# Decoder layer on eight cores: memory-output projection joined with its norm by tiles, and the feed-forward in one pass over 2064 rows

## The chip, the cores and the metric

The kernel runs on all 8 cores of one Trainium2 chip. Each core works on its own prompt (2048 rows) and on 16 of the 128 sample rows; the cores exchange nothing. Every core has a tensor engine (PE, with its weight loads as PEld), a vector engine (VectorE, DVE), a scalar engine (ScalarE, ACT), GpSimd (POOL) and SyncE (SP). The metric is the time on the device in microseconds (us) of the slowest core, as a median of runs.

## What is computed

One step of a hybrid decoder layer for prompt and sample rows: a mixer of convolution and gated DeltaNet, cross-attention into 256 memory tokens, a SwiGLU feed-forward, and a final norm. The part that the change touches is this:

```python
def rms_norm(x, g, eps=1e-6):
    xf = x.astype(jnp.float32)
    y = xf * lax.rsqrt(jnp.mean(xf * xf, axis=-1, keepdims=True) + eps)
    return (y * g.astype(jnp.float32)).astype(x.dtype)

def swiglu(h, w_gate, w_up, w_down):
    return (jax.nn.silu(h @ w_gate) * (h @ w_up)) @ w_down
...
    x = x + memory_attend(rms_norm(x, norm_mem_q), mem_k, mem_v, w_mq, w_mo)
    x = x + swiglu(rms_norm(x, norm_ffn), w_gate, w_up, w_down)
...
    y_prompt = rms_norm(xp, norm_f)
    y_sample = rms_norm(xs, norm_f)
```

`memory_attend` ends in a product with `w_mo` (1024 x 1024). The model width is 1024, the feed-forward width 2816.

## The kernel before

The program is written by hand for each engine, in stages with a barrier of all five engines between them (`barrier(e, k)`). Inside a stage the engines meet through semaphores: `up` counts a finished step, `on` waits for one. Matmul operands are bf16, sums stand in eight PSUM banks `ps[0]` to `ps[7]` of 512 f32 columns. The residual `x1` holds all 2064 rows of a core in SBUF, as 16 tiles of 128 rows and one of 16 (`NT` = 16, the tile `t` = 16 is the sample tile).

The last three pieces of the program are these.

*Projection* (`pe_mo`, `dve_mo`, behind barrier 8). POOL loads `w_mo` in 16 requests. For each tile PE runs two groups of eight matmuls (`mm8`, lines 348 to 351), one for each half of 512 columns, into two pairs of banks in turn, and VectorE adds each half to `x1`. The input is `aoT`, which is the buffer `hT`. ScalarE and SP have nothing to do.

*Feed-forward* (`pe_ffn` and its counterparts, behind barrier 9). It runs in two halves of the rows, `th` = 0 with 8 tiles and `th` = 1 with 9. For each half:

1. Norm. `norm_act`, `norm_dve` and `norm_pe` square (ScalarE), take the mean (VectorE), the root (ScalarE), reciprocal and scale (VectorE) of each tile, PE transposes it in eight pieces of 128 columns and ScalarE and VectorE in turn copy it to `hT4`. PE starts on the feed-forward only when all tiles of the half are there (`normed`).
2. Twice (`fh` = 0, 1: the feed-forward width is cut into 2 x 1408): gate and up products for 11 pieces of 128 feed-forward columns, in blocks of 512 rows, with a third block of 16 rows (the sample tile) in `th` = 1. Each block takes `mm8` for gate and `mm8` for up. ScalarE takes the Silu of gate into `sgf` once both are done, VectorE multiplies it with up into `aT`. Block `q` uses bank pair `q % 2`, so PE waits for VectorE's product of block `q - 2`. Then the down product: for each half of the output columns and each tile 11 matmuls into one of four banks, which VectorE adds to `x1`.
3. Final norm of the half, tile by tile: ScalarE squares tile `t` only behind VectorE's scale of tile `t - 1`; SP stores each tile when it is scaled.

Weights come through POOL's queue in requests of 128 rows, with a cast from f32 to bf16: `wg` and `wu` in groups of 256 columns (8 requests each, two buffers, so that a group is loaded once the group before the last is used up), `wdn` in two halves of 11 requests, behind the third and the fifth group. Both halves of the rows load all weights again.

## Time and profile before

| | us |
|---|---|
| median of 3 runs | 2648.82 (2647.37 to 2650.32) |
| profiled execution: span of the slowest core (core 2) | 2645.4 |
| spans of the eight cores | 2627.8 to 2645.4 |
| PE busy with matmuls | 1688.4 (64%) |
| VectorE busy | 951.9 (36%) |
| ScalarE busy | 661.7 (25%) |
| POOL busy | 390.5 (15%) |

The profiled execution's own time outside the span is not shown; its span lies 3.4 us under the median of the runs. The page lists busy times over the whole span, and these are averages over stages that differ much, so the trace is read in stretches: the table of windows gives, for a stretch, how long each engine was busy, the granted TensorE clock as a share of 2.4 GHz and the share and rate of the DMA engines. The timeline gives instructions one after another, with the idle time before an instruction and what ended it. Matmuls overlap, so the busy time of a group holds one end of the pipeline.

### The profile page before, as it was taken

To read this page: it belongs to the slowest core of one execution; us is meant where nothing else is said; L and a number is where in the kernel's file an instruction comes from. 1 tells how busy PE (TensorE), PEld (TensorE's weight loads), DVE (VectorE), ACT (ScalarE), POOL (GpSimd) and SP (SyncE) were. 2 spreads that over 40 slices of the span, in tenths; PEclk is the share of its full clock that TensorE was granted. 3 is DMA by queue.
4 is the path that set the end of the run, shared out by engine and by line. 5 is a ranking of instruction groups with operands and counts; after the bars stand their busy time and mean duration, and the time that the engine had idled before them with its cause. 6 is when DMAs were issued, how large, how long until landed. Compare 5 with 4: busy or idle time off the path is not lost.

```text
span 2645.4 us, 28423 instructions; the slowest of 8 cores (2627.8 to 2645.4 us)
## 1 busy us (share of the span) xinstructions
PE 1688.4 (64%) x9552; PEld 982.2 (37%) x9552; DVE 951.9 (36%) x2224; ACT 661.7 (25%) x1436; POOL 390.5 (15%) x663
## 2 busy tenths in 40 slices
PE   1787647787555555555663964344477999478984
PEld 1343212334444444454232453333343444234442
DVE  3212345552555555523224085322213121421213
ACT  3211356753333333310014352000002101221012
POOL 1000010000111111100111000000012728035240
PEclk9999768997555556655786975555577999789997
DMA  7200021000000000024564003222223849137261
GB/s 169 54 0 1 1 41 17 1 1 6 1 1 1 1 1 1 1 67 117 131 128 72 1 1 128 95 96 95 96 32 48 101 47 113 66 42 91 25 76 65
DMA packets 133309, 134.25 MB, mean 51 GB/s; under 512 B 22158, under 2 KB 115982, under 8 KB 133135
## 3 DMA queue, kind: packets, MB, share of 16 engines
q0 software_dynamic: 87552, 51.44, 15.8%
q1 hardware_dynamic: 45615, 81.01, 9.4%
q8 instruction: 79, 1.29, 0.2%
q14 instruction: 63, 0.52, 0.1%
HBM read 168.57 MB, written 16.37 MB: 70 GB/s over the span
## 4 chain that ended last, share of the span: by engine, by line
PE 48%; DVE 17%; ACT 10%; issue 10%; DMA 10%; POOL 3%; SPq 1%; DVEq 0%; ACTq 0%; POOLq 0%
PE ps L350 20%; PE ps L2093 6%; PE ps L573 5%; PE ps L1943 4%; DMA Kt_as<-cmk 3%; PE ps L351 3%; PE ps L1162 2%; ACT Y_d L1171 2%; DVE prod_as L1889 2%; DMA xin_b<-x_p 1%; DVE nxn_m L413 1%; PE ps L1045 1%; DMA ndel_s<-Sn_ds 1%; ACT sfl_q L819 1%; ACT sfl_q L815 1%
## 5 line engine op out<-in xcount | busy, mean ns | idle before, releaser
L1943 PE MATMUL ps<-pS_as,Vt_as 128*128 128x1 f32 x512 | 111.3, 352 | 163.1 <-ACT pS_as L1951 163.1
L350 PE MATMUL ps<-hT_f,wg_f 128*128 128x512 bf16 (+1 forms) x770 | 158.4, 343 | 32.0 <-DVE aT_f L2141 26.3
L1943 PEld LDWEIGHTS ps<-pS_as,Vt_as 128*128 128x128 f32 x512 | 110.4, 332 | 164.1 <-issue 164.1
L2141 DVE TENSOR_TENSOR aT_f<-ps,sgf_f 128x512 bf16<-128x512 f32 (+1 forms) x110 | 62.6, 586 | 295.3 <-ACT sgf_f L2110 295.3
L2093 PE MATMUL ps<-wdn_f,aT_f 128*128 128x512 bf16 (+1 forms) x748 | 162.7, 379 | 6.6 <-DVE aT_f L2141 6.6
L438 PE MATMUL ps<-idb_m,nxn_m 128*128 128x128 bf16 (+1 forms) x424 | 51.7, 298 | 171.4 <-DVE nrs_m L408 82.2
L355 POOL DMA_DIRECT2D wg_f<-w_gate x192 | 102.5, 606 | 365.0 <-PE ps L351 294.8
L350 PE MATMUL ps<-hT_f,wu_f 128*128 128x512 bf16 (+1 forms) x770 | 156.0, 339 | 0.0
L350 PE MATMUL ps<-hT_m,wsl_m 128*128 128x512 bf16 (+2 forms) x742 | 155.2, 350 | 0.0
L2110 ACT ACTIVATE sgf_f<-ps 128x512 f32<-128x512 f32 (+1 forms) x110 | 54.2, 513 | 370.1 <-PE ps L351 370.1
L573 PE MATMUL ps<-upad_bu,diag_b 128*128 128x512 bf16 x496 | 117.1, 401 | 26.5 <-DVE diag_b L686 26.5
L438 PEld LDWEIGHTS ps<-idb_m,nxn_m 128*128 128x128 bf16 (+1 forms) x424 | 39.6, 135 | 184.7 <-issue 184.7
L2093 PEld LDWEIGHTS ps<-wdn_f,aT_f 128*128 128x128 bf16 (+1 forms) x748 | 72.1, 97 | 96.4 <-issue 10.2
L1889 DVE TENSOR_TENSOR prod_as<-ps,Kt_as 128x512 f32<-128x512 f32 x64 | 41.2, 685 | 185.0 <-DMA Kt_as<-cmk 183.5
L1162 PE MATMUL ps<-PT_d,Y_d 128*128 128x128 bf16 x320 | 44.1, 286 | 99.3 <-ACT Y_d L1171 94.1
L350 PEld LDWEIGHTS ps<-hT_f,wg_f 128*128 128x128 bf16 x770 | 66.2, 98 | 109.3 <-issue 39.1
L355 POOL DMA_DIRECT2D wu_f<-w_up x192 | 104.1, 676 | 0.0
L350 PEld LDWEIGHTS ps<-hT_f,wu_f 128*128 128x128 bf16 x770 | 66.3, 98 | 74.8 <-issue 3.8
L355 POOL DMA_DIRECT2D wsl_m<-w_in x56 | 29.7, 600 | 415.1 <-SPq L359 274.2
L2150 DVE TENSOR_TENSOR x_x<-ps,x_x 128x512 f32<-128x512 f32 (+1 forms) x68 | 47.0, 691 | 120.0 <-PE ps L2093 120.0
L1124 POOL TENSOR_TENSOR EBoff_d<-E_d,cst_m 128x512 bf16<-128x512 f32 x16 | 27.8, 1740 | 421.1 <-DVE E_d L1097 421.1
L350 PEld LDWEIGHTS ps<-hT_m,wsl_m 128*128 128x128 bf16 (+1 forms) x742 | 63.1, 101 | 68.3 <-issue 15.6
(339 smaller groups left out, 3194.2 us busy)
## 6 DMA issues: line engine op xcount, KB each, us to landing
Vt_as<-cmv SPq DMA_DIRECT2D x32, 512.0 KB, 4.4
Kt_as<-cmk SPq DMA_DIRECT2D x32, 512.0 KB, 6.1
wdn_f<-w_down POOLq DMA_DIRECT2D x88, 128.0 KB, 5.9
wg_f<-w_gate POOLq DMA_DIRECT2D x160, 64.0 KB, 2.9
wu_f<-w_up POOLq DMA_DIRECT2D x160, 64.0 KB, 3.3
xin_b<-x_p SPq DMA_DIRECT2D x16, 512.0 KB, 4.4
S_ds<-sdel SPq DMA_DIRECT2D x32, 256.0 KB, 3.1
xr_o<-x_p SPq DMA_DIRECT2D x16, 512.0 KB, 3.4
```

What stands on the lines that cost most here:

```text
L350: pe.e.matmul(out, lhsT=lhs(kc), rhs=rhs(kc), start=(kc == 0), stop=False)
L351: return pe.e.matmul(out, lhsT=lhs(7), rhs=rhs(7), start=False, stop=True)
L355: pool.e.dma_start(out=dst[:, k, 0:ncols], in_=wd[r0 + k * 128:r0 + (k + 1) * 128, c0:c0 + ncols]).then_inc(*up16(sem, *step))
L438: ins = pe.e.transpose(out=psb[j % 2][:, kc * 128:kc * 128 + n], in_=nxn[j % 3][:n, kc * 128:(kc + 1) * 128], identity=idb[:n, :n])
L573: ins = pe.e.matmul(ps[4 + g % 2][:, 0:n], lhsT=diag[:, j, :], rhs=rhs, start=(j == 0), stop=(j == 30))
L1162: ins = pe.e.matmul(ps[5][:, HS[h]], lhsT=Y[nx][:, HS[h]], rhs=PT[cur][:, HS[h]], start=True, stop=True)
L1171: act.e.activation(out=Y[m % 2][:], in_=ps[6][:, :], func=AF.Copy).then_inc(*up("act_d", "Y", t, m))
L1889: ins = dve.e.tensor_tensor(out=prod[:, hs], in0=ps[3 + half][:, :], in1=Kt[k % 2][:, hs], op=ALU.mult)
L1943: ins = pe.e.matmul(ps[7][:, c:c + 1], lhsT=Vt[s % 3][:, mt, c * 128:(c + 1) * 128], rhs=pS[:, mt, h:h + 1], start=(mt == 0), stop=(mt == 1))
L2093: ins = pe.e.matmul(ps[4 + r % 4][:n, :], lhsT=aT[:, k, ti * 128:ti * 128 + n], rhs=wdn[half][:, k, :], start=(k == 0), stop=(k == 10))
L2110: act.e.activation(out=sgf[q % 2][:, 0:n], in_=ps[(q % 2) * 2][:, 0:n], func=AF.Silu).then_inc(*up("act_f", "sg", q))
L2141: dve.e.tensor_tensor(out=aT[:, gi * 2 + cc, t0:t0 + n], in0=ps[(q % 2) * 2 + 1][:, 0:n], in1=sgf[q % 2][:, 0:n], op=ALU.mult).then_inc(*u ...
```

## The change

Four things are done.

The projection and the norm of the feed-forward become one loop over tiles, behind barrier 8: PE runs the projection of tile `step` and then transposes tile `step - 3`; ScalarE squares tile `step`, takes the root of `step - 1` and copies `step - 3`; VectorE adds tile `step`, takes the mean of `step - 1`, scales `step - 2` and copies `step - 3`. The projection's sums use six banks, the transposes two. The norm is written in place into `hT`, for all 17 tiles. The gain is loaded by SP in this stage. The helpers of the norm are taken out of `norm_act`, `norm_dve` and `norm_pe` as functions of their own; the other norms do as before.

The feed-forward then runs once over all 2064 rows, in five blocks of 416, 416, 416, 416 and 400 rows, with three bank pairs and three `sgf` buffers; ScalarE waits for the gate half alone. The down product runs tile by tile, with both halves of the columns of a tile in a row, in two banks.

The final norm runs inside the last down loop: VectorE adds tile `t`, then finishes tile `t - 1`.

Each weight is loaded once, with one request for all 8 (or 11) pieces of 128 rows in place of 8 (or 11). The two halves of `wdn` stand behind the third and fourth group. These loads still begin behind barrier 9.

```diff
-    B = Alloc(nc, mXe, None, "mo")
-    wmo = [B.t([128, 8, 512], BF16, "wmo%d" % i) for i in range(2)]
-    B = Alloc(nc, off_hT, off_cT, "f1")
-    TH = 1024
-    hT4 = B.t([128, 8, TH + NS], BF16, "hT4")
+    hT3 = hT
+    B = Alloc(nc, off_cT, mX, "f2")
     wg = [B.t([128, 8, 256], BF16, "wg%d" % i) for i in range(2)]
     wu = [B.t([128, 8, 256], BF16, "wu%d" % i) for i in range(2)]
-    B = Alloc(nc, off_cT, mX, "f2")
-    gF = B.t([128, 1024], F32, "gF")
-    sgf = [B.t([128, 512], F32, "sgf%d" % i) for i in range(2)]
-    fs = B.t([128, 8], F32, "fs")
     B = Alloc(nc, mXe, None, "f3")
-    aT = B.t([128, 11, TH + NS], BF16, "aT")
+    wmo = [B.t([128, 8, 512], BF16, "wmo%d" % i) for i in range(2)]
+    B = Alloc(nc, mXe, None, "f4")
+    aT = B.t([128, 11, TT], BF16, "aT")
     wdn = [B.t([128, 11, 512], BF16, "wdn%d" % i) for i in range(2)]
+    sgf = [B.t([128, 416], F32, "sgf%d" % i) for i in range(3)]
+    fs = [B.t([128, 8], F32, "fs%d" % i) for i in range(2)]
+    gF = gam
...
-    J1, JKV, J2, J3 = 0, 17, 19, (36, 44)
+    J1, JKV, J2, J3 = 0, 17, 19, 36
...
+    def sp_mo(sp):
+        sp.e.dma_start(out=gam[:], in_=pr_d[:, PR_GFFN:PR_GFFN + 1024]).then_inc(*up16("gam", 3))
...
     def pe_mo(pe):
...
-        for t in range(NT + 1):
-            n, c0 = rows(t), t * 128
-            if t >= 2:
-                pe.wait_ge(*on("dve_mo", "x1", t - 2))
-            for half in range(2):
-                mm8(pe, ps[(t % 2) * 2 + half][:n, :], lambda kc: aoT[:, kc, c0:c0 + n],
-                    lambda kc: wmo[half][:, kc, :]).then_inc(*up("pe_mo", "mm", t, half))
+        for step in range(NT + 4):
+            t = step
+            if t <= NT:
+                n, c0 = rows(t), t * 128
+                if t >= 3:
+                    pe.wait_ge(*on("dve_mo", "x1", t - 3))
+                for half in range(2):
+                    mm8(pe, ps[2 + (t % 3) * 2 + half][:n, :], lambda kc: aoT[:, kc, c0:c0 + n],
+                        lambda kc: wmo[half][:, kc, :]).then_inc(*up("pe_mo", "mm", t, half))
+            t = step - 3
+            if t >= 0:
+                norm_transpose(pe, J3 + t, rows(t))
+    def act_mo(act):
+        for step in range(NT + 4):
+            t = step
+            if t <= NT:
+                act.wait_ge(*on("dve_mo", "x1", t))
+                norm_square(act, J3 + t, x1[:rows(t), t, :], rows(t))
+            t = step - 1
+            if 0 <= t <= NT:
+                norm_root(act, J3 + t, rows(t))
+            t = step - 3
+            if t >= 0 and (J3 + t) % 2 == 0:
+                act.wait_ge(*on("pe_mo", "mm", min(t + 3, NT), 1))
+                norm_evict_act(act, J3 + t, rows(t), t * 128, hT3)
 
     def dve_mo(dve):
...
+            t = step - 1
+            if 0 <= t <= NT:
+                norm_mean(dve, J3 + t, rows(t))
+            t = step - 2
+            if 0 <= t <= NT:
+                if t == 0:
+                    dve.wait_ge(*on("gam", 3))
+                norm_scale(dve, J3 + t, x1[:rows(t), t, :], rows(t))
+            t = step - 3
+            if t >= 0 and (J3 + t) % 2 == 1:
+                dve.wait_ge(*on("pe_mo", "mm", min(t + 3, NT), 1))
+                norm_evict_dve(dve, J3 + t, rows(t), t * 128, hT3)
+    FB = [(i * 416, 416) for i in range(4)] + [(1664, 400)]
+    NF = 110
+    def fq(q):
+        f, bi = (q % 55) // 5, q % 5
+        return q // 55, f, FB[bi][0], FB[bi][1]
+    def fgroup(q):
+        fh, f, _, _ = fq(q)
+        return fh * 6 + f // 2, f % 2
+    def pe_gate_up(pe, q):
+        fh, f, t0, n = fq(q)
+        g, cc = fgroup(q)
+        pe.wait_ge(*on("gu%d" % (g % 2), g))
+        if q >= 3:
+            pe.wait_ge(*on("dve_f", "a", q - 3))
+        b = 2 * (q % 3)
+        mm8(pe, ps[b][:, 0:n], lambda kc: wg[g % 2][:, kc, cc * 128:(cc + 1) * 128],
+            lambda kc: hT3[:, kc, t0:t0 + n]).then_inc(*up("pe_f", "g", q))
+        mm8(pe, ps[b + 1][:, 0:n], lambda kc: wu[g % 2][:, kc, cc * 128:(cc + 1) * 128],
+            lambda kc: hT3[:, kc, t0:t0 + n]).then_inc(*up("pe_f", "u", q))
+    def act_gate(act, q):
+        n = fq(q)[3]
+        act.wait_ge(*on("pe_f", "g", q))
+        if q >= 3:
+            act.wait_ge(*on("dve_f", "a", q - 3))
+        act.e.activation(out=sgf[q % 3][:, 0:n], in_=ps[2 * (q % 3)][:, 0:n],
+                         func=AF.Silu).then_inc(*up("act_f", "sg", q))
+    def dve_up(dve, q):
+        fh, f, t0, n = fq(q)
+        if q >= 55:
+            dve.wait_ge(*on("pe_f", "dn", 0, NT, 1))
+        dve.wait_ge(*on("act_f", "sg", q))
+        dve.wait_ge(*on("pe_f", "u", q))
+        dve.e.tensor_tensor(out=aT[:, f, t0:t0 + n], in0=ps[2 * (q % 3) + 1][:, 0:n], in1=sgf[q % 3][:, 0:n],
+                            op=ALU.mult).then_inc(*up("dve_f", "a", q))
+    def pe_down(pe, fh, t):
+        n = rows(t)
+        for half in range(2):
+            if (fh, t) != (0, 0):
+                pe.wait_ge(*on("dve_f", "x", *((fh, t - 1, half) if t else (0, NT, half))))
+            for k in range(11):
+                ins = pe.e.matmul(ps[6 + half][:n, :], lhsT=aT[:, k, t * 128:t * 128 + n],
+                                  rhs=wdn[half][:, k, :], start=(k == 0), stop=(k == 10))
+            ins.then_inc(*up("pe_f", "dn", fh, t, half))
+    def dve_down(dve, fh, t):
+        n = rows(t)
+        for half in range(2):
+            hs = slice(half * 512, (half + 1) * 512)
+            dve.wait_ge(*on("pe_f", "dn", fh, t, half))
+            dve.e.tensor_tensor(out=x1[:n, t, hs], in0=ps[6 + half][:n, :], in1=x1[:n, t, hs],
+                                op=ALU.add).then_inc(*up("dve_f", "x", fh, t, half))
+    def pool_ffn(pool):
+        for g in range(12):
+            fh, gi = g // 6, g % 6
+            c0, nc_ = fh * 1408 + gi * 256, 256 if gi < 5 else 128
+            if g >= 2:
+                fq_, gi_ = (g - 2) // 6, (g - 2) % 6
+                pool.wait_ge(*on("pe_f", "u", fq_ * 55 + min(gi_ * 2 + 2, 11) * 5 - 1))
+            sem = "gu%d" % (g % 2)
+            pool.e.dma_start(out=wg[g % 2][:, :, 0:nc_],
+                             in_=w_gate[:, c0:c0 + nc_].rearrange("(k p) c -> p k c", p=128)).then_inc(
+                *up16(sem, "g", g))
+            pool.e.dma_start(out=wu[g % 2][:, :, 0:nc_],
+                             in_=w_up[:, c0:c0 + nc_].rearrange("(k p) c -> p k c", p=128)).then_inc(
+                *up16(sem, g))
+            if gi == 2 or gi == 3:
+                half = gi - 2
+                if fh == 1:
+                    pool.wait_ge(*on("pe_f", "dn", 0, NT, half))
+                pool.e.dma_start(out=wdn[half][:, :, :],
+                                 in_=w_down[fh * 1408:(fh + 1) * 1408, half * 512:(half + 1) * 512].rearrange(
+                                     "(k p) c -> p k c", p=128)).then_inc(*up16("wdn%d" % half, fh))
+    def pe_ffn(pe):
+        for fh in range(2):
+            for q in range(fh * 55, fh * 55 + 55):
+                pe_gate_up(pe, q)
+            pe.wait_ge(*on("dve_f", "a", fh * 55 + 54))
+            pe.wait_ge(*on("wdn0", fh))
+            pe.wait_ge(*on("wdn1", fh))
+            for t in range(NT + 1):
+                pe_down(pe, fh, t)
+    def final_square(act, t):
+        n = rows(t)
+        act.wait_ge(*on("dve_f", "x", 1, t, 1))
+        act.wait_ge(*on("act_f", "sq", t - 1) if t else on("act_n", "sq", J3 + 16))
+        if t >= 2:
+            act.wait_ge(*on("dve_f", "y", t - 2))
+        act.e.activation(out=njunk[:n, :], in_=x1[:n, t, :], func=AF.Square,
+                         accum_out=fs[t % 2][:n, 0:1]).then_inc(*up("act_f", "sq", t))
+    def act_ffn(act):
+        for q in range(NF):
+            act_gate(act, q)
+        for step in range(NT + 2):
+            if step <= NT:
+                final_square(act, step)
+            t = step - 1
+            if t >= 0:
+                act.wait_ge(*on("dve_f", "ms", t))
+                act.e.activation(out=fs[t % 2][:rows(t), 2:3], in_=fs[t % 2][:rows(t), 1:2],
+                                 func=AF.Sqrt).then_inc(*up("act_f", "sd", t))
+    def dve_final(dve, t):
+        n, f = rows(t), fs[t % 2]
+        dve.wait_ge(*on("act_f", "sq", t))
+        dve.e.tensor_scalar(out=f[:n, 1:2], in0=f[:n, 0:1], scalar1=1.0 / 1024, scalar2=1e-6, op0=ALU.mult,
+                            op1=ALU.add).then_inc(*up("dve_f", "ms", t))
+        dve.wait_ge(*on("act_f", "sd", t))
+        dve.e.reciprocal(out=f[:n, 3:4], in_=f[:n, 2:3]).then_inc(*up("dve_f", "rc", t))
+        dve.wait_ge(*on("dve_f", "rc", t))
+        dve.e.scalar_tensor_tensor(out=x1[:n, t, :], in0=x1[:n, t, :], scalar=f[:n, 3:4], in1=gF[:n, :],
+                                   op0=ALU.mult, op1=ALU.mult).then_inc(*up("dve_f", "y", t))
+    def dve_ffn(dve):
+        for q in range(55):
+            dve_up(dve, q)
+        for t in range(NT + 1):
+            dve_down(dve, 0, t)
+        for q in range(55, NF):
+            dve_up(dve, q)
+        dve.wait_ge(*on("gF"))
+        for t in range(NT + 1):
+            dve_down(dve, 1, t)
+            if t >= 1:
+                dve_final(dve, t - 1)
+        dve_final(dve, NT)
+    def sp_ffn(sp):
+        sp.wait_ge(*on("dve_n", "xn", J3 + NT))
+        sp.e.dma_start(out=gF[:], in_=pr_d[:, PR_GF:PR_GF + 1024]).then_inc(*up16("gF"))
+        for t in range(NT + 1):
...
         barrier(act, 8)
+        act_mo(act)
...
         barrier(sp, 8)
+        sp_mo(sp)
         barrier(sp, 9)
```

In the projection on VectorE, `x1` is the residual, `nrs` holds a tile's mean, root and reciprocal, `nxn` the scaled tile and `gam` the gain. Before, at the end of the projection and the start of the norm:

```order
L2009 TENSOR_TENSOR x1_x1_166<-ps2,x1_x1_166 128x512 [waits pe_mo]
L2009 TENSOR_TENSOR x1_x1_166<-ps3,x1_x1_166 128x512 [waits pe_mo]
L2009 TENSOR_TENSOR x1_x1_166<-ps0,x1_x1_166 16x512 [waits pe_mo]
L2009 TENSOR_TENSOR x1_x1_166<-ps1,x1_x1_166 16x512 [waits pe_mo]
L402 TENSOR_SCALAR nrs0_m11_53<-nrs0_m11_53 128x1 [waits bar,gF,act_n]
L402 TENSOR_SCALAR nrs1_m12_54<-nrs1_m12_54 128x1 [waits act_n]
L408 RECIPROCAL nrs0_m11_53<-nrs0_m11_53 128x1 [waits act_n]
L413 SCALAR_TENSOR_TENSOR nxn0_m8_50<-x1_x1_166,nrs0_m11_53,gam_m6_48 128x1024 [waits gam,dve_n]
L402 TENSOR_SCALAR nrs2_m13_55<-nrs2_m13_55 128x1 [waits act_n]
```

The changed kernel, in the middle of the joined loop:

```order
L2025 TENSOR_TENSOR x1_x1_166<-ps4,x1_x1_166 128x512 [waits pe_mo]
L2025 TENSOR_TENSOR x1_x1_166<-ps5,x1_x1_166 128x512 [waits pe_mo]
L381 TENSOR_SCALAR nrs0_m11_53<-nrs0_m11_53 128x1 [waits act_n]
L386 RECIPROCAL nrs2_m13_55<-nrs2_m13_55 128x1 [waits act_n]
L390 SCALAR_TENSOR_TENSOR nxn2_m10_52<-x1_x1_166,nrs2_m13_55,gam_m6_48 128x1024 [waits dve_n]
L395 COPY hT_m14_56<-ps1 128x8x128 [waits pe_n]
L2025 TENSOR_TENSOR x1_x1_166<-ps6,x1_x1_166 128x512 [waits pe_mo]
L2025 TENSOR_TENSOR x1_x1_166<-ps7,x1_x1_166 128x512 [waits pe_mo]
L381 TENSOR_SCALAR nrs1_m12_54<-nrs1_m12_54 128x1 [waits act_n]
```

The norm of an earlier tile now stands between the additions of two tiles.

On PE, gate (`wg0`) and up (`wu0`) products of the first group, before, in the second half of the rows, around the block of 16 columns:

```order
L350 MATMUL ps3<-hT4_f11_209,wu0_f14_212 128x512 x7
L351 MATMUL ps3<-hT4_f11_209,wu0_f14_212 128x512
L350 MATMUL ps0<-hT4_f11_209,wg0_f12_210 128x16 [waits dve_f]
L350 MATMUL ps0<-hT4_f11_209,wg0_f12_210 128x16 x6
L351 MATMUL ps0<-hT4_f11_209,wg0_f12_210 128x16
L350 MATMUL ps1<-hT4_f11_209,wu0_f14_212 128x16 x7
L351 MATMUL ps1<-hT4_f11_209,wu0_f14_212 128x16
L350 MATMUL ps2<-hT4_f11_209,wg0_f12_210 128x512 [waits dve_f]
L350 MATMUL ps2<-hT4_f11_209,wg0_f12_210 128x512 x6
```

The changed kernel, around its block of 400 columns:

```order
L348 MATMUL ps1<-hT_m14_56,wu0_f23_209 128x416 x7
L349 MATMUL ps1<-hT_m14_56,wu0_f23_209 128x416
L348 MATMUL ps2<-hT_m14_56,wg0_f21_207 128x400 [waits dve_f]
L348 MATMUL ps2<-hT_m14_56,wg0_f21_207 128x400 x6
L349 MATMUL ps2<-hT_m14_56,wg0_f21_207 128x400
L348 MATMUL ps3<-hT_m14_56,wu0_f23_209 128x400 x7
L349 MATMUL ps3<-hT_m14_56,wu0_f23_209 128x400
L348 MATMUL ps4<-hT_m14_56,wg0_f21_207 128x416 [waits dve_f]
L348 MATMUL ps4<-hT_m14_56,wg0_f21_207 128x416 x6
```

The narrow block is gone, and the banks `ps4` and `ps5` have joined the rotation, so that a block follows the third block before it on the same banks.

On VectorE, at the end of the program, `fs` holds the sums of the final norm. Before, these rows end the program, and the last additions stand far ahead of them:

```order
L2155 TENSOR_SCALAR fs_f24_217<-fs_f24_217 128x1 [waits act_f]
L2158 RECIPROCAL fs_f24_217<-fs_f24_217 128x1 [waits act_f]
L2160 SCALAR_TENSOR_TENSOR x1_x1_166<-x1_x1_166,fs_f24_217,gF_f21_214 128x1024 [waits dve_f]
L2155 TENSOR_SCALAR fs_f24_217<-fs_f24_217 16x1 [waits act_f]
L2158 RECIPROCAL fs_f24_217<-fs_f24_217 16x1 [waits act_f]
L2160 SCALAR_TENSOR_TENSOR x1_x1_166<-x1_x1_166,fs_f24_217,gF_f21_214 16x1024 [waits dve_f]
```

The changed kernel, near the end of the last down loop:

```order
L2097 TENSOR_TENSOR x1_x1_166<-ps6,x1_x1_166 128x512 [waits pe_f]
L2097 TENSOR_TENSOR x1_x1_166<-ps7,x1_x1_166 128x512 [waits pe_f]
L2156 TENSOR_SCALAR fs0_f47_219<-fs0_f47_219 128x1
L2159 RECIPROCAL fs0_f47_219<-fs0_f47_219 128x1 [waits act_f]
L2161 SCALAR_TENSOR_TENSOR x1_x1_166<-x1_x1_166,fs0_f47_219,gam_m6_48 128x1024 [waits dve_f]
L2097 TENSOR_TENSOR x1_x1_166<-ps6,x1_x1_166 16x512 [waits pe_f]
L2097 TENSOR_TENSOR x1_x1_166<-ps7,x1_x1_166 16x512 [waits pe_f]
L2156 TENSOR_SCALAR fs1_f48_220<-fs1_f48_220 128x1
L2159 RECIPROCAL fs1_f48_220<-fs1_f48_220 128x1 [waits act_f]
```

The scale of a tile now stands behind the additions of the next one, and its sums have two buffers.

## Rows read from the trace of the kernel before

**Rows 1.** The head of the page: span, instructions, spans of all cores.

```profile
span 2645.4 us, 28423 instructions; the slowest of 8 cores (2627.8 to 2645.4 us)
```

**Rows 2.** Windows of core 2: length, busy us (instructions) by engine, clock, DMA share, GB/s.

```profile
1948.85:2009.46 60.61, 60.61 (x272) 26.66 (x272) 22.81 (x33) 0.00 (x0) 0.00 (x0) 0.97 0.00 1
2009.46:2037.22 27.76, 8.09 (x66) 6.22 (x66) 15.14 (x29) 15.08 (x29) 16.89 (x32) 0.58 0.77 114
2037.22:2118.59 81.37, 78.29 (x353) 34.65 (x354) 15.21 (x22) 14.42 (x23) 53.55 (x102) 0.98 0.73 87
2118.59:2156.73 38.14, 38.14 (x177) 17.30 (x178) 10.38 (x15) 0.00 (x0) 8.72 (x17) 1.00 0.36 44
2156.73:2238.99 82.26, 77.82 (x353) 34.64 (x351) 15.91 (x23) 13.15 (x22) 53.56 (x102) 0.98 0.77 89
2277.14:2329.11 51.97, 8.46 (x73) 6.51 (x73) 29.15 (x56) 26.04 (x55) 0.00 (x0) 0.53 0.20 81
2329.11:2428.57 99.46, 84.65 (x528) 40.40 (x529) 16.11 (x33) 15.25 (x34) 54.81 (x104) 0.97 0.64 77
...
2611.42:2645.40 33.98, 0.00 (x0) 0.00 (x0) 14.96 (x28) 12.29 (x26) 0.00 (x0) 0.54 0.31 126
```

**Rows 3.** Timeline, start of the second half: start, us, engine, line, operation, count, [idle before].

```profile
2336.75 0.60 ACT L2110 ACTIVATE sgf_f<-ps 128x512 f32<-128x512 f32 x1
...
2337.45 0.69 DVE L2141 TENSOR_TENSOR aT_f<-ps,sgf_f 128x512 bf16<-128x512 f32 x1 [9.08 <-ACT sgf_f L2110]
...
2338.67 0.32 PE L350 MATMUL ps<-hT_f,wg_f 128*128 128x16 bf16 x7
...
2340.47 1.67 PE L350 MATMUL ps<-hT_f,wg_f 128*128 128x512 bf16 x7 [1.25 <-DVE aT_f L2141]
```

**Rows 4.** Timeline, first gate and up matmuls after the first norm.

```profile
2037.22 3.14 PE L350 MATMUL ps<-hT_f,wg_f 128*128 128x512 bf16 x7 [1.05 <-DVE hT_f L419]
...
2042.51 1.67 PE L350 MATMUL ps<-hT_f,wg_f 128*128 128x512 bf16 x7
```

**Rows 5.** Timeline, memory attention: 128- and 256-column matmuls at the full clock.

```profile
1564.92 0.61 PE L1787 MATMUL ps<-idb_m,pbf_at 128*128 128x128 bf16 x8 [1.12 <-DVE pbf_at L1778]
...
1565.41 1.05 PE L1807 MATMUL ps<-ptb_at,vmem_h 128*128 128x128 bf16 x16
...
1566.30 1.04 PE L1735 MATMUL ps<-kmT_h,qa_mq 128*128 128x256 bf16 x8
```

**Rows 6.** Timeline: end of the projection, then weight loads of the first half.

```profile
2009.08 0.38 PE L351 MATMUL ps<-wmo_mo,hT_m 128*16 128x512 bf16 x1
2009.57 0.68 DVE L2009 TENSOR_TENSOR x_x<-ps,x_x 16x512 f32<-16x512 f32 x1 [1.05 <-PE ps L351]
...
2010.84 4.23 POOL L355 DMA_DIRECT2D wg_f<-w_gate  x8 [69.73 <-DVEq L359]
...
2067.39 4.23 POOL L355 DMA_DIRECT2D wg_f<-w_gate  x8 [5.18 <-PE ps L351]
...
2095.91 1.67 PE L350 MATMUL ps<-hT_f,wg_f 128*128 128x512 bf16 x7 [1.01 <-DMA wu_f<-w_up]
```

**Rows 7.** DMA issues: destination and source, queue, count, KB each, us to landing.

```profile
wg_f<-w_gate POOLq DMA_DIRECT2D x160, 64.0 KB, 2.9
```

**Rows 8.** Timeline, final norm of the second half, and the last store.

```profile
2612.41 1.28 ACT L2123 ACT_TABLE_LOAD   x1 [17.86 <-DVE fs_f L2155]
...
2632.90 1.06 ACT L2120 ACTIVATE njunk_m<-x_x 128x1024 bf16<-128x1024 f32 x1 [1.75 <-DVE x_x L2160]
...
2634.40 0.20 ACT L2123 ACTIVATE fs_f<-fs_f 128x1 f32<-128x1 f32 x1 [0.35 <-DVE fs_f L2155]
...
2634.97 1.28 DVE L2160 SCALAR_TENSOR_TENSOR x_x<-x_x,fs_f,gF_f 128x1024 f32<-128x1024 f32 x1
...
2643.19 0.33 SPq L2044 DMA_DIRECT2D y_s<-x_x  x1
```

**Rows 9.** Windows of all cores, first down pass: core 5's.

```profile
2118.00:2157.00 39.00, 39.00 (x183) 17.63 (x182) 10.38 (x15) 1.79 (x3) 0.00 (x0) 1.00 0.00 1
```

255 lines of the change are left out of this document (59 added, 196 removed).

## The prediction

> **What bounds the kernel now.** The page gives a span of 2645.4 us on the slowest core [rows 1], 3.4 us under the median of the runs, 2648.8; I sum against the span and carry the 3.4 over. The change touches what runs after the first matmul of the memory-output projection, at 1948.85. I cut that stretch of 696.6 us with the table of windows [rows 2], at the points where the chain of waits goes from one kind of work to the next. In that table compare the length of a stretch with PE's busy time and clock. Projection: 60.6 us, PE never idle. First norm: 27.8 us, PE busy 8.1. Gate/up, four stretches: 81.4, 82.3, 99.5 and a fourth of 96.5 that looks like the third, 359.6 in all. Down, four: the first of 38.1 is shown, the second is like it, those of the second half (nine tiles in place of eight) take 43.2 each, 162.7 in all. Between the halves 52.0 us, with PE busy 8.5 and its clock at 0.53; behind the last matmul 34.0 us with no matmul. So PE is the bound where it has work, and about 110 us are norms with PE nearly idle. In the gate/up stretches of the second half PE is idle again and again: 15 us of the 99.5.
>
> The timeline shows why [rows 3]. Two pairs of PSUM banks are in rotation, and every third block has 16 columns. Its matmuls are over in 0.4 us, so the next 512-wide block needs the banks of the block just before it, and PE waits 1.25 us for VectorE. In the first half there is no such block, and VectorE and ScalarE keep up with blocks of 3.45 us.
>
> **Gate/up.** All three kinds of width stand in the trace at the full clock [rows 4, 5]: eight transposes of 128 columns take 0.61 us, eight matmuls of 256 take 1.04, seven of 512 take 1.67, each with about 0.17 us of pipeline end (a lone one of 512 takes 0.38 [rows 6], and they start 0.216 apart). That is 0.055, 0.109 and 0.215 per matmul: proportional to the columns. So 416 columns cost 0.176 and 400 cost 0.169; 16 matmuls per block pair, four blocks of 416 and one of 400 make 13.97 us per 128 columns of the feed-forward, and 22 of those 307.3 us. A block now takes 2.8 us, VectorE's and ScalarE's part of it scales from 0.69 and 0.60 us to about 0.57 and 0.50 [rows 3], ScalarE starts already behind the gate half, and three bank pairs rotate, so I see no wait of PE. **Minus 359.6, plus 307.3: -52.3.** What can uncover it is the weights: a group of gate and up columns is 1.05 MB written. From 2067.4 on POOL issued a group, a half of the down weights and another group (3.5 MB), and at 2095.9 PE had just waited 1.0 us for the last of them: 28.3 us, 125 GB/s [rows 6]. A group is now used for 28 us and is loaded once, not twice; group plus down weights need 8.4 and 11.5 us, in all 20 of the 28.
>
> **Down.** 748 matmuls of 512 columns as before, 0.216 each: 162 us, -0.7. Two banks per pass in place of four: VectorE sees a finished group 0.28 us behind its last column (2009.08 + 0.22, then 2009.57 [rows 6]) and adds it in 0.69, while PE works 2.4 us on the other bank: no wait in the first pass. Each hand-over from gate/up costs VectorE's last product, 0.28 + 0.57 + 0.1, twice: **+1.9** (before inside the stretches).
>
> **Projection and first norm.** PE adds eight transposes to each of the 14 steps that still have a projection behind them: 0.49 us each [rows 5], 6.9 us, so the last projection matmul streams out at 2009.5 + 6.9 = 2016.3. VectorE then has per tile two additions (0.69, as its product of that width [rows 3]), mean and reciprocal (0.15 each), one scale (1.28 [rows 8]) and every other tile a copy of 0.68: 3.3 us of work per 3.95 us of PE. That is the tightest place here. Additions must wait for their half, but late ones eat the pause between the halves, and three bank pairs cover it. After the last matmul VectorE works off: addition to +0.97, mean, scale of tile 14 and copy to +3.4, tile 15 to +5.0, tile 16 to +6.4, its transpose and copy end at +7.3, 2023.6. Barrier and first DMA issue take 0.6, as 2010.25 to 2010.84 before [rows 6]. Before, the first weights loaded under the norm; now **PE waits for them in the open**. Eight requests of 128 rows took POOL 4.23 us, sixteen 8.5, and the landing of one takes 2.9 [rows 6, 7]: 11.4 if two requests of 1024 rows behave like sixteen of 128. The new form is not in the trace. If nothing moves before a whole request is described, it is three times 4.2 plus 2.4 (the 2.9 less 0.5 for its own 64 KB) = 15.0; if a request of any size is issued as fast as one of 128 rows, the bytes alone, 8.4 + 2.4 = 10.8. No row is nearer to one of these ends, so I take 13, and PE starts at 2037.2. **That is just where it started before: 0.** The join only pays because all 17 tiles are now normalised there. Cold clock: after the norm PE took 5.3 us for its first pair of 3.45 [rows 4], 1.8 lost; it has stood longer now, so **+2.2**. (The old losses of this kind are inside the 359.6.)
>
> The Trainium skill, "DMA: Bandwidth & Descriptors", section "Anatomy of one DMA — SWDGE (gpsimd) path", prices a request at about 2.0 us fixed plus its bytes at 436 GB/s: an estimate of 3.2 us for each 512 KB request and about 4.4 us for both together, so the total would be some 9 us lower than mine. The trace, at 125 GB/s with all eight cores loading, speaks against that.
>
> **Between the halves.** The norm of the second half goes into the term above and the final norm of the first half into the last loop: **-52.0.**
>
> **Last loop and tail.** The final norm was a chain through VectorE and ScalarE of 3.45 us per tile [rows 8]: square 1.06, to 1.15 with the read of its sum; root 0.20, mean and reciprocal some 0.15 each; scale 1.28; 0.1 between them. Now it runs beside 4.75 us of matmuls per tile, with tile t-1 scaled behind tile t's additions. From the second half of tile t being visible (0): addition to 0.69, ScalarE's square from 0.79, the root of t-1 stands behind it and ends at 2.04, reciprocal to 2.30, scale to 3.69, next addition to 4.31, PE sees it at 4.36 and wants the bank at 4.47. **0.1 us of slack in 4.75**: no stall, but nearly. ScalarE's table load (1.28 [rows 8]) falls once into the chain: +1.3. After the last addition (0.69) the same chain runs for tiles 15 and 16: 3.69 for tile 15, mean, root, reciprocal and scale of tile 16 to 5.82, then the store and the end as before, 2643.11 to 2645.4, 2.3. With 0.28 of PE's end: 8.4. **34.0 becomes 8.4 + 1.3: -24.3.** The stores, one of 512 KB in 4.75 us, had 3.45 before.
>
> **Sum.** 2037.2 + 2.2 + 307.3 + 162 + 1.9 + 1.3 + 8.4 = 2520.3, that is 125.1 us under the span; 2648.8 - 125.1 = **2523.7, forecast 2524 us.**
>
> **Rivals.**
> *Joined loops paced by VectorE and ScalarE.* The slack in the last loop is 0.1 us and in the projection 0.6. The old norm stretch shows how such chains exceed their busy time: 29 us busy in 52. If each of both loops takes 0.65 us more per tile, +22 us: 2546; if only one, 2535. For it: the small slack. Against: the additions and the root are ordered so that nothing waits for the newest tile.
> *Large requests load slower.* At half of 125 GB/s the first group lands 11 us later, and in each pass the fifth group, queued behind down weights, comes 13 us late: +37, 2561. For it: the form is new, and POOL alone orders it. Against: same row lengths, same bytes.
> *The clock is taken back.* Each 10 us at 1.2 in place of 2.4 GHz costs 5. If a fifth of the 469 us of matmul work went at the lower level, +94: 2618. For it: PE now works 470 us with hardly a gap. Against: in the densest stretch, 2118 to 2157, all eight cores were granted 1.00, the full 2.4 GHz, with PE busy throughout, core 5 for one [rows 9]. The Trainium skill, "TensorE: Matmul & The Clock Gate", section "Seeing it yourself", warns of a limit of 13/16 of the clock when several cores of a die run dense matmuls; by it the feed-forward would take an estimated 108 us more, about 2632 in all. By that rule the stretch in rows 9 should already show less than 1.00, and does not.
> *Slower than before.* Same mechanism as the second rival, but decisive: the feed-forward now loads 17.3 MB in order through POOL. If the rate of the new requests is under 28 GB/s, 17.3 MB take more than the 608 us that the old code needed from its first gate matmul to the end, and the time is over 2649. It decides from 38 us per group.
>
> **Chances.** The forecast (within 9 us of 2524) 0.62; loops paced 0.17; slow requests 0.12; clock 0.05; slower 0.02; better than 2515 0.02. The range reaches from 2513 (first load 10.8, no table load on the path, cold start 1.8, and 6 us for the scatter of cores, whose spans lie 17 us apart [rows 1]) to 2550, with all of the paced loops and the milder part of the slow requests. A measurement can tell about 0.2%, 5 us, from no change: faster 0.97, same 0.01, slower 0.02.
>
> **What would show it.** Right: one PE start some 88 us after the first projection matmul; gate/up at 13.97 us per five blocks with no wait for VectorE; each down pass 81 us; PE's last matmul about 8 us before the end; clock 1.00 from the second block on. Wrong: waits of down matmuls on the addition beyond the first tile (last loop), waits of projection matmuls or transposes on VectorE (projection), waits of gate matmuls on weights after the first group, or granted clock under 1.00 inside the passes.

## The result, and the profile after

The changed kernel takes 2524.83 us as a median of 4 runs, beside 2649.57 us before in the same comparison: a ratio of 0.9529 with a 95% interval of 0.9512 to 0.9546, 125 us less. One of the four executions on each side (2702.35 and 2624.8 us) ran for a time at a lower granted clock on one die, as some executions of other kernels here did (0.81 in the first gate/up pass of cores 4 and 5 in one of them), and such an execution counts in these two medians, but not in a ratio or a length. The profiled execution took 2521.21 us. On the page, this answers to [rows 1]:

```profile
span 2519.7 us, 28046 instructions; the slowest of 8 cores (2507.8 to 2519.7 us)
...
PE 1670.4 (66%) x9552; PEld 1000.0 (40%) x9552; DVE 949.8 (38%) x2224; ACT 660.0 (26%) x1434; POOL 166.9 (7%) x219
```

POOL fell from 390.5 us busy to 166.9; PE, VectorE and ScalarE have lost 18 us or less. So of the 125.7 us between the two spans some 108 are time in which PE stood. The table of windows cuts the tail of the slowest core (now core 5) at the same kinds of points as [rows 2]: stretch, length, busy time of PE, PEld, VectorE, ScalarE and POOL with instruction counts, granted clock, DMA share and rate.

```profile
1952.61:2020.17 67.56, 67.56 (x376) 32.94 (x376) 45.41 (x82) 27.54 (x55) 0.00 (x0) 0.96 0.00 1
2020.17:2037.01 16.84, 2.69 (x34) 2.01 (x33) 6.04 (x11) 2.74 (x6) 3.52 (x4) 0.60 0.67 105
2037.01:2193.49 156.48, 155.44 (x881) 86.53 (x882) 32.36 (x55) 29.60 (x56) 11.44 (x13) 0.99 0.40 55
2193.49:2274.46 80.97, 80.97 (x375) 36.30 (x376) 22.81 (x33) 0.00 (x0) 1.25 (x2) 1.00 0.10 14
2274.46:2429.18 154.72, 153.68 (x882) 85.99 (x882) 33.04 (x56) 28.31 (x55) 9.18 (x10) 1.00 0.31 43
2429.18:2511.60 82.42, 81.15 (x374) 35.40 (x374) 43.97 (x78) 21.17 (x48) 0.00 (x0) 1.00 0.22 91
2511.60:2519.70 8.10, 0.00 (x0) 0.00 (x0) 3.66 (x7) 1.44 (x4) 0.00 (x0) 0.71 0.35 132
```

Seven stretches: projection with norm, the pause behind it, gate/up, down, gate/up, down, tail. In five of them the length is PE's busy time, but for about 1 us each. What PE waited for around and after the start of the projection stands in the list of waits, which leaves out the shortest (total us, times, longest; the first entry is the wait for `w_mo`, which ends as these stretches begin):

```profile
PE ps L348 <- DMA wmo_f<-w_mo: 16.1, 1, 16.1
PE ps L348 <- DMA wu_f<-w_up: 10.2, 1, 10.2
PE ps L404 <- DVE nxn_m L390: 2.6, 2, 2.1
PE ps L2088 <- DVE aT_f L2079: 2.1, 2, 1.0
PE ps L404 <- DVE nrs_m L386: 1.3, 1, 1.3
PE ps L2088 <- DVE x_x L2097: 1.3, 1, 1.3
```

No gate or up matmul waits for VectorE any more, where [rows 3] had 1.25 us per group of blocks, and weights of the feed-forward are waited for once. The same list of the kernel before, from its first gate matmul to its last down matmul, has these entries among others:

```profile
PE ps L350 <- DVE aT_f L2141: 26.3, 20, 1.7
...
PE ps L2093 <- DVE aT_f L2141: 6.6, 4, 1.8
PE ps L350 <- DMA wu_f<-w_up: 3.9, 3, 2.6
```

The first is the wait behind the narrow blocks, the second the hand-over from gate/up to down, four times in place of two.

**Where the cores differ.** The first projection matmul starts anywhere between 1937.3 and 1950.6 us on the eight cores before, and between 1938.7 and 1952.6 after, in code that the change does not touch. From there to the end a core took 690.5 to 696.6 us before (mean 692.7) and takes 566.9 to 569.1 after (mean 567.5): 125.2 less in the mean. The slowest core gained 129.5 (696.6 to 567.1) and started its projection 3.8 us later.

### The profile page after: what moved, and what is told of

Its sections match the earlier page's. It is cut to its first block, busy times and chain, and to the rows that moved or that the text cites. A ratio compares the mean times of both kernels' runs of the same rounds, so it can differ in the third digit from the quotient of the medians.

```text
span 2519.7 us, 28046 instructions; the slowest of 8 cores (2507.8 to 2519.7 us)
## 1 busy us (share of the span) xinstructions
PE 1670.4 (66%) x9552; PEld 1000.0 (40%) x9552; DVE 949.8 (38%) x2224; ACT 660.0 (26%) x1434; POOL 166.9 (7%) x219
## 4 chain that ended last, share of the span: by engine, by line
PE 53%; DVE 17%; issue 9%; ACT 9%; DMA 9%; POOL 1%; SPq 1%; DVEq 0%; ACTq 0%; POOLq 0%
PE ps L348 23%; PE ps L2088 6%; PE ps L565 5%; PE ps L1935 4%; DMA Kt_as<-cmk 4%; PE ps L349 3%; PE ps L1154 2%; DMA xin_b<-x_p 2%; ACT Y_d L1163 2%; DVE prod_as L1881 2%; PE ps L1496 1%; PE ps L1037 1%; DVE nxn_m L390 1%; ACT sfl_q L811 1%; ACT sfl_q L807 1%
## 5 line engine op out<-in xcount | busy, mean ns | idle before, releaser
L2079 DVE TENSOR_TENSOR aT_f<-ps,sgf_f 128x416 bf16<-128x416 f32 (+1 forms) x110 | 64.7, 588 | 255.2 <-PE ps L349 240.0
L348 PE MATMUL ps<-hT_m,wg_f 128*128 128x416 bf16 (+1 forms) x770 | 153.5, 340 | 10.2 <-DMA wu_f<-w_up 10.2
L348 PE MATMUL ps<-hT_m,wu_f 128*128 128x416 bf16 (+1 forms) x770 | 152.7, 338 | 0.0
L2070 ACT ACTIVATE sgf_f<-ps 128x416 f32<-128x416 f32 (+1 forms) x110 | 56.6, 515 | 329.5 <-PE ps L349 329.5
L348 PEld LDWEIGHTS ps<-hT_m,wg_f 128*128 128x128 bf16 x770 | 75.5, 98 | 70.0 <-issue 11.7
L348 PEld LDWEIGHTS ps<-hT_m,wu_f 128*128 128x128 bf16 x770 | 75.5, 98 | 59.5 <-issue 0.8
L565 PEld LDWEIGHTS ps<-upad_bu,diag_b 128*128 128x128 bf16 x496 | 50.3, 102 | 92.7 <-issue 40.3
L1178 DVE TENSOR_TENSOR PT_d<-ps,PT_d 128x512 bf16<-128x512 f32 x80 | 55.3, 691 | 70.1 <-PE ps L1154 69.1
L1154 PEld LDWEIGHTS ps<-PT_d,Y_d 128*128 128x128 bf16 x320 | 26.4, 122 | 115.6 <-issue 115.6
L348 PE MATMUL ps<-wmo_f,hT_m 128*128 128x512 bf16 (+1 forms) x238 | 59.7, 393 | 16.1 <-DMA wmo_f<-w_mo 16.1
```

The lines of the kernel that those rows point to most:

```text
L348: pe.e.matmul(out, lhsT=lhs(kc), rhs=rhs(kc), start=(kc == 0), stop=False)
L565: ins = pe.e.matmul(ps[4 + g % 2][:, 0:n], lhsT=diag[:, j, :], rhs=rhs, start=(j == 0), stop=(j == 30))
L1154: ins = pe.e.matmul(ps[5][:, HS[h]], lhsT=Y[nx][:, HS[h]], rhs=PT[cur][:, HS[h]], start=True, stop=True)
L1178: dve.e.tensor_tensor(out=PT[nx][:], in0=ps[5][:, :], in1=PT[cur][:], op=ALU.add).then_inc(*up("dve_d", "PT", t, m))
L2070: act.e.activation(out=sgf[q % 3][:, 0:n], in_=ps[2 * (q % 3)][:, 0:n], func=AF.Silu).then_inc(*up("act_f", "sg", q))
L2079: dve.e.tensor_tensor(out=aT[:, f, t0:t0 + n], in0=ps[2 * (q % 3) + 1][:, 0:n], in1=sgf[q % 3][:, 0:n], op=ALU.mult).then_inc(*up("dve_f", ...
```

## Experiments

Times are of the slowest core. Since the start of the projection scatters by some 14 us between the cores, the verdicts rest on the length of a stretch, not on the total. Where no ratio is given, an experiment rests on one execution, and every mean over the eight cores is of one execution. The diffs are cut; `...` marks what is left out.

**1. Small requests.** The loads in pieces of 128 rows again, the order kept.

```diff
-            pool.e.dma_start(out=wg[g % 2][:, :, 0:nc_], ...
-            pool.e.dma_start(out=wu[g % 2][:, :, 0:nc_], ...
+            load_w(pool, wg[g % 2], w_gate, 0, 8, c0, nc_, sem, ("g", g))
+            load_w(pool, wu[g % 2], w_up, 0, 8, c0, nc_, sem, (g,))
...
+                load_w(pool, wdn[half], w_down, fh * 1408, 11, half * 512, 512, "wdn%d" % half, (fh,))
```

> The changed kernel with the weights of the feed-forward asked for in requests of 128 rows again, 8 or 11 per load; all else as changed. The open question is the term that the prediction put at 13 us (bounds 10.8 to 15.0) and that came out at 9.25 from the first request to the first gate matmul. Theory A: POOL's issue, 0.53 us per 128 rows, was the pace of the small requests, and the large ones (0.90 us each) let the DMA engines set it. Then the first gate matmul starts 11.4 us or later behind the first request, 2 us later than in the changed kernel, and the total is 2 us longer, since all later loads stay hidden (20 of 28 us). Theory B: the bytes set it in both forms; then 9.25 us again and the same total. A wait of PE on weights after the first group would show that the large requests also hide the down weights' load.

2526.9 us. From POOL's first request to the first gate matmul the eight cores take 11.2 to 12.3 us (mean 11.7), beside 9.3 to 11.3 (mean 10.6) with large requests in the changed kernel; but five other executions with the same large requests (runs 2 to 4, 6 and 7 below) have means of 10.9 to 11.4. Gate/up takes 156.3 and 154.8, down 80.9, as in the changed kernel, and only the first group is waited for. So by these executions the form of the requests is worth between 0.3 and 1.1 us at the start, less than the 2 us of theory A, and nothing behind it. That POOL is busy 126 us in place of 26 with the loads of the feed-forward costs nothing, as nobody waits for POOL.

**2. Two bank pairs with blocks of 416.** `q % 3` and `q - 3` become `q % 2` and `q - 2` in PE, ScalarE and VectorE.

```diff
-        if q >= 3:
-            pe.wait_ge(*on("dve_f", "a", q - 3))
-        b = 2 * (q % 3)
+        if q >= 2:
+            pe.wait_ge(*on("dve_f", "a", q - 2))
+        b = 2 * (q % 2)
...
```

> The changed kernel with two bank pairs and two sgf buffers in gate/up in place of three, and the same five blocks of 416 and 400 rows. Theory A (the prediction's reading): what made PE wait before was the block of 16 columns, whose 0.4 us do not cover VectorE's and ScalarE's 1.7 us; blocks of 2.8 us do cover them. Then the two gate/up stretches keep 156.5 and 154.7 us within 1 us, and the third pair buys nothing. Theory B: the third pair is what took the waits away; then each of 110 blocks waits up to 0.3 us, +10 to +30 us.

Its three executions took 2568.1 to 2619.3 us and are not used for times. The same kernel again:

> Five blocks of 416 to 400 columns with two bank pairs in place of three, once more. Theory A (the widths took the narrow block's wait away, the third pair adds nothing): gate/up passes of 156.5 and 154.8 us, no gate matmul waits for VectorE, about 2525 us. Theory B (the third pair carries part of it): waits of gate matmuls for VectorE's product, 0.5 us or more per block, 28 us or more in all, 2550 us.

2521.3 us; gate/up 157.0 and 154.8 us, down 80.9. The list of waits has the same entries as in the changed kernel, and none of a gate matmul for VectorE. With blocks of nearly one width the third bank pair buys nothing.

**3. Three bank pairs with blocks of 512 and 16.** The `sgf` buffers grow to 512 columns with the blocks.

```diff
...
-    FB = [(i * 416, 416) for i in range(4)] + [(1664, 400)]
+    FB = [(i * 512, 512) for i in range(4)] + [(T, NS)]
```

> The changed kernel with blocks of 512, 512, 512, 512 and 16 rows and still three bank pairs. Theory A: with three pairs the narrow block costs only its own floor, 0.40 us for its 32 matmuls in place of 0.11 for 16 more columns, so 0.3 x 22 = +6 us over both gate/up stretches, and no wait on VectorE. Theory B: even with three pairs the block after the narrow one waits for the product of two blocks before; then 0.5 to 1.3 us x 22 more, +17 to +35 us.

2526.0 us, the one execution of three that is used. Gate/up takes 159.3 and 157.4 us, 2.8 and 2.6 more per pass, and no gate matmul waits for VectorE. So beyond its columns a narrow block costs about 0.25 us (2.7 / 11), and nothing else shows. (Its gate and up halves are 16 matmuls, not the 32 of the expectation.)

**4. Both: two bank pairs, blocks of 512 and 16.** The edits of 2 and 3 together.

```diff
...
-    FB = [(i * 416, 416) for i in range(4)] + [(1664, 400)]
+    FB = [(i * 512, 512) for i in range(4)] + [(T, NS)]
...
-        b = 2 * (q % 3)
+        b = 2 * (q % 2)
...
```

> The changed kernel with blocks of 512, 512, 512, 512 and 16 rows and two bank pairs: the old block rule in the one pass. Theory A: the old stall of 1.25 us comes back once per 128 feed-forward columns, with the 0.3 us of the narrow block: 22 x 1.55 = +34 us; less if ScalarE's earlier start (it waits for the gate half alone) shortens the chain behind a block by its 0.6 us, then 22 x 0.95 = +21. Theory B (width alone, no stall): +6, as with three pairs.

2540.3 us; gate/up 167.3 and 164.4 us. The timeline shows the wait of [rows 3] again, in smaller form:

```profile
2065.84 0.60 ACT L2070 ACTIVATE sgf_f<-ps 128x512 f32<-128x512 f32 x1 [2.86 <-PE ps L349]
...
2067.26 0.32 PE L348 MATMUL ps<-hT_m,wg_f 128*128 128x16 bf16 x7
...
2067.46 0.32 PE L348 MATMUL ps<-hT_m,wu_f 128*128 128x16 bf16 x7
...
2067.53 0.77 DVE L2079 TENSOR_TENSOR aT_f<-ps,sgf_f 128x512 bf16<-128x512 f32 x2 [2.76 <-PE ps L349]
...
2068.36 1.67 PE L348 MATMUL ps<-hT_m,wg_f 128*128 128x512 bf16 x7 [0.56 <-DVE aT_f L2079]
```

ScalarE takes the Silu while PE still does the up half (2065.84, up ends at 2067.4), so only VectorE's product stands between the last up column and the next gate: 0.56 us per wait, 11.1 us in 20 waits. Run 4 takes 15.0 us more than run 3 in the two passes, 1.0 of it in a longer cold start of its slowest core. The second pass has no cold start: 7.0 us more, of which ten waits are 5.6. The other 0.14 us per wait I put down to PE's pipeline filling again, which was not tried by itself. Before, the Silu stood in that chain as well: 1.25. One remedy is enough, equal widths or a third pair; the widths also save the 5.5 us of run 3.

**5. The norm behind the projection.** The projection loop alone, then barrier 9, then the norm of all 17 tiles while the first weights load; the rest as changed. Shown is PE's part.

```diff
-        for step in range(NT + 4):
-            t = step
-            if t <= NT:
...
-            if t >= 0:
-                norm_transpose(pe, J3 + t, rows(t))
+        for t in range(NT + 1):
...
+        norm_pe(pe, J3, N17)
...
```

> The changed kernel with the join undone: the projection's loop alone, then barrier 9, then the norm of all 17 tiles with the old schedule, while the first weights load; gate/up starts when all tiles are there. Theory A (the prediction's): the old norm takes 2.6 us per tile with about 8 us of start, so 17 tiles take 50 us, from which the joined form's 6.9 us of transposes, 7.0 us behind the last matmul, barrier and 9.25 us of open load go off: the first gate matmul starts 60.6 + 1 + 50 = 111 us after the first projection matmul in place of 84.4, +27 us, all else the same. Theory B: the norm behind the projection pays for itself by hiding the load, +15 us or less.

2545.2 us, the one execution of two that is used. The projection takes 61.1 us in place of 67.6, the pause behind it 48.4 in place of 16.8: 109.4 from the first projection matmul to the first gate matmul, where core 5 of the changed kernel needs 84.4. In the mean of the cores the whole stretch to the end is 592.4 us in place of 567.5. In its list of waits PE now waits for the scaled tiles, and the weights are not in the list, since they land under the norm:

```profile
PE ps L404 <- DVE nxn_m L390: 24.2, 16, 2.6
...
PE ps L404 <- DVE nrs_m L386: 6.7, 1, 6.7
```

The join is worth 25 us, and would be worth more if it did not lay the first load open.

**6. The final norm behind the down loop.** ScalarE also goes back to the old order: it squares a tile only behind VectorE's scale of the tile before (its edit is not shown).

```diff
...
         for t in range(NT + 1):
             dve_down(dve, 1, t)
-            if t >= 1:
-                dve_final(dve, t - 1)
-        dve_final(dve, NT)
+        for t in range(NT + 1):
+            dve_final(dve, t)
```

> The changed kernel with the final norm behind the last down loop, as a chain of 17 tiles with the old order (square of a tile behind the scale of the one before). Theory A: 17 x 3.45 + 1.3 for the table load + 2.3 for the end = 62 us behind the last addition in place of 8.1, and the last down pass loses its 1.26 us stall: +53 us. Theory B: additions done early let the chain of the first tiles run beside matmuls; not possible in this order on VectorE, so less than +45 would show that the reading of the chain is wrong.

2574.7 us. From the end of the second gate/up to the end of the span 143.2 us, where the changed kernel takes 90.5: 52.7 more. The tiles follow each other 3.44 us apart (scales at 2517.26 and 2520.70), the chain of [rows 8], and PE has nothing to do in it. The run takes back two things at once, the overlap with the down matmuls and the order of the squares. A norm behind the loop whose squares run ahead was not tried. By its busy times alone VectorE needs 1.6 us per tile (0.15, 0.16 and 1.28), an estimate of 27 us for 17 tiles in place of 58, so some 30 of the 52.7 may be the old order's.

**7. A longer chain in the last loop.** An idle copy of 416 columns on VectorE for each tile.

```diff
                 dve_final(dve, t - 1)
+                dve.e.tensor_copy(out=sgf[t % 3][:, 0:416], in_=gF[:, 0:416])
```

> The changed kernel with one more VectorE copy of 128 x 416 f32 behind each tile's final scale in the last loop, into a buffer that nobody reads; I put it at about 0.4 us (the additions of 512 from PSUM take 0.69). It tests the 0.1 us of slack that the prediction gave the last loop. Theory A: all but 0.1 us of the copy shows as a wait of the next tile's down matmuls, 0.3 us x 15 = +4.5 us in the last down pass. Theory B: the slack is larger than the copy, and PE does not wait beyond the table load's stall: 0.

The copy takes 0.37 us and moves VectorE's next addition back by 0.29. The last down loop takes 84.8 us in place of 82.4, half of theory A's 4.5 us more. VectorE's mean marks the tiles, and the timeline of this kernel shows it at

```profile
2470.95 0.14 DVE L2156 TENSOR_SCALAR fs_f<-fs_f 128x1 f32<-128x1 f32 x1
...
2475.99 0.14 DVE L2156 TENSOR_SCALAR fs_f<-fs_f 128x1 f32<-128x1 f32 x1
...
2480.74 0.14 DVE L2156 TENSOR_SCALAR fs_f<-fs_f 128x1 f32<-128x1 f32 x1
```

that is 5.04 and 4.75 us apart, in turn, through the loop; without the copy the same step is 4.75 from tile 2 to tile 14. So 0.29 us is lost at every second tile, where one down matmul starts 0.51 us behind the one before it in place of 0.22. PE is idle for 0.13 us of this, a wait too short for the list, and the rest is its new start. An addition that is 0.29 us late thus makes PE wait 0.13: the slack is about 0.16. Each such stop moves the matmuls behind it back as well, and the next tile then has no stop.

**8. The first loads before the barrier.** POOL issues two groups ahead of barrier 9, with the buffers free since long before.

```diff
+        pool_ffn(pool, range(2))
         barrier(pool, 9)
-        pool_ffn(pool)
+        pool_ffn(pool, range(2, 12))
```

> The changed kernel with the loads of the first two groups of gate and up columns issued behind w_mo's, before barrier 9. Theory A: the 9.25 us in the open go, the first gate matmul starts about 0.5 us behind the barrier, so 9 us less, 2516 against 2525 in the median; PE still stands some 6 us in the norm's end and starts cold. Theory B: the early loads compete with w_mo, which PE waits for at that point, and the start of the projection moves out by the bytes in front, or nothing is gained because something else (ScalarE's table load, the barrier) is as late.

2513.13 us as a median, a ratio to the kernel before of 0.9499 (0.9475 to 0.9522), which overlaps with that of the changed kernel. The stretches tell the two apart: from the first projection matmul to the end the cores take 556.6 to 558.0 us, where the changed kernel takes 566.9 to 569.1. The pause behind the projection is 7.4 us in place of 16.8. On the timeline:

```profile
2026.90 0.36 PE L404 MATMUL ps<-idb_m,nxn_m 16*128 16x16 bf16 x8 [0.94 <-DVE nxn_m L390]
...
2028.01 2.58 PE L348 MATMUL ps<-hT_m,wg_f 128*128 128x416 bf16 x7 [0.75 <-ACTq L357]
...
2033.49 1.40 PE L348 MATMUL ps<-hT_m,wg_f 128*128 128x416 bf16 x7
```

What is left is VectorE's work on the last tiles and 0.75 us of barrier. The first pair still runs cold: 5.48 us from 2028.01 to 2033.49, at a granted clock of 0.50, where a warm one takes 2.81. Theory B's conflict with `w_mo` is not settled: PE waits 19.1 us for `w_mo` in the mean of the cores here, 18.7 and 18.0 in runs 9 and 10, and 16.6 to 18.2 in the executions without early loads. That is ahead of the stretches compared here.

**9. The feed-forward starts between the last transposes.** No barrier 9 on any engine, so the first weights load right behind `w_mo` as well; the first two blocks follow the transposes of tiles 13 and 14, in the bank pairs that the projection has left. Waits for the copied tiles take the barrier's place.

```diff
                 norm_transpose(pe, J3 + t, rows(t))
+            if step >= NT:
+                if step == NT:
+                    pe_gate_up(pe, 0)
+                elif step == NT + 1:
+                    pe_gate_up(pe, 1)
...
+    BP = [2, 4, 0]
...
+        if q < 2:
+            pe.wait_ge(*on("dve_mo", "x1", 15 + q))
...
-        barrier(pe, 9)
...
```

> The barrier between projection and feed-forward goes, the first weights load behind the projection's own, and the first two gate/up blocks run on PE between the last transposes. Theory A (the open stretch of 16.8 us and the cold pair of 1.7 us behind it are PE standing idle with no resource short): VectorE still works off the last tiles for 7.0 us after the last projection matmul; two blocks cover 5.6 us of these, block 2 waits for the last copy, some 1.5 to 2.5 us. From the last projection matmul to the end of the first gate/up pass 157 to 158 us in place of 173.3, so about 2509 us. Theory B (VectorE and ScalarE, whose products for block 0 stand behind the last tiles' norm, pace the start): the blocks gain nothing over the early loads alone, first pass ends 164.8 us after the projection as there, 2513 us or more.

2505.67 us, a ratio to before of 0.9476 (0.9459 to 0.9493), and from the first projection matmul to the end 549.9 us in the mean of the cores, where the changed kernel takes 567.5 and run 8 557.3. From the last projection matmul to the end of the first gate/up pass 157.3 us in place of 173.3, and in the mean of the cores 157.4 in place of 175.0. By the ratios the gain over the changed kernel is 0.0053, or 14 us, beside 17.6 by the stretch.

```profile
2022.12 0.62 PE L404 MATMUL ps<-idb_m,nxn_m 128*128 128x128 bf16 x8
2022.58 1.39 PE L348 MATMUL ps<-hT_m,wg_f 128*128 128x416 bf16 x7
...
2025.40 0.61 PE L404 MATMUL ps<-idb_m,nxn_m 128*128 128x128 bf16 x8
...
2028.66 0.90 PE L404 MATMUL ps<-idb_m,nxn_m 128*128 128x128 bf16 x16
2030.21 1.39 PE L348 MATMUL ps<-hT_m,wg_f 128*128 128x416 bf16 x7 [0.66 <-DVE hT_m L395]
```

One wait of 0.66 us is all that is left of the pause, and the first gate group already runs at the full pace (1.39 us for seven). PE was busy without a gap up to it, and the granted clock stands at 1.00 there:

```profile
2010.00:2022.00 12.00, 12.00 (x74) 5.92 (x72) 8.86 (x17) 5.54 (x11) 0.00 (x0) 1.00 0.01 1
2022.00:2030.00 8.00, 7.55 (x65) 4.74 (x64) 6.06 (x11) 2.80 (x7) 0.00 (x0) 1.00 0.11 18
```

**10. And the table loaded early.** As 9, with one root of a single number on ScalarE ahead of the last down loop.

```diff
             act_gate(act, q)
+        act.e.activation(out=fs[1][:1, 5:6], in_=nrs[0][:1, 1:2], func=AF.Sqrt).then_inc(*up("act_f", "tbl"))
```

> As the kernel with the early start, and ScalarE takes one root of a single number ahead of the last down loop, which loads its table there. Theory A: the wait of a down matmul for VectorE's addition at the first tile (1.26 us before) goes, the rest stays: 1.3 us less than the early start alone, about 2507.5 us; only the trace can tell this. Theory B (the load only moves into the first tile's chain): the wait stays, at another tile.

2504.62 us, a ratio of 0.9479 (0.9462 to 0.9496): by the runs alone not to be told from 9. The trace tells it (548.6 us in the mean of the cores). ScalarE loads the table and takes the root in the hand-over, behind the Silu of the last block, and is done 0.2 us ahead of the first down matmul (2412.81). The 1.3 us wait of a down matmul for `x_x` is gone:

```profile
2411.09 1.28 ACT L2156 ACT_TABLE_LOAD   x1
2412.38 0.20 ACT L2156 ACTIVATE fs_f<-nrs_m 1x1 f32<-1x1 f32 x1
```

PE's list of waits from 2010 us on:

```profile
PE ps L2100 <- DVE aT_f L2091: 2.1, 2, 1.0
PE ps L348 <- DVE hT_m L395: 0.7, 1, 0.7
```

Versions 9 and 10 are the fastest here: 0.9476 and 0.9479 of the kernel before, where the changed kernel has 0.9529.

## Why the prediction was right, step by step

**Gate/up (-52.3).** Shown. 13.97 us per five blocks: the second pass takes 154.72 with 1.04 of hand-over, 153.68 of matmuls, and the prediction had 153.65. Of the 48.4 us between 359.6 and the two passes (156.48 and 154.72, with their cold start and hand-overs), runs 3 and 4 undo 20.5: 5.5 by the widths, 15.0 by the wait in its smaller form, and either of the two remedies removes the wait. The list of waits gives the larger part of the rest, which no run undid: the Silu behind both halves made the 20 waits 26.3 us long in place of 11.1, the hand-overs were 6.6 in place of 2.1, and later weights were waited for by 3.9. The part about three rotating pairs was not needed (run 2).

**Down, hand-overs (-0.7, +1.9).** 80.97 and, without the table's 1.26 us, 81.16; the hand-overs are 1.04 each.

**Projection (67.5 expected to the last matmul, 67.56 measured).** PE never stopped: the rival of paced loops does not hold, although VectorE is busy 45.4 of 67.6 us. That the number fits is luck. A group of transposes moves the next projection matmul back by 0.44 us, not 0.49, and stands ahead of one in 13 steps, not 14, so the term of 6.9 was 5.7. Core 5 made up for it with a slower start: its first 16 projection matmuls took 6.4 us, those of the core that the prediction started from 5.1. The eight cores take 65.6 to 67.6 us, 66.4 in the mean.

**The pause behind it.** The norm's end was put at +7.3 and came at +7.0, the first request 0.6 us behind it as predicted. **The load was the term of the sum that was mis-sized most**: 13 us by the middle of 10.8 and 15.0. Core 5 took 9.25, the shortest of the eight, whose mean is 10.6:

```profile
2026.88 0.28 ACT L376 ACTIVATE hT_m<-ps 128x128 bf16<-128x128 bf16 x1 [1.89 <-PE ps L404]
...
2027.76 0.90 POOL L2108 DMA_DIRECT2D wg_f<-w_gate  x1 [81.60 <-ACTq L357]
2028.64 0.89 POOL L2111 DMA_DIRECT2D wu_f<-w_up  x1
...
2037.01 2.59 PE L348 MATMUL ps<-hT_m,wg_f 128*128 128x416 bf16 x7 [10.22 <-DMA wu_f<-w_up]
...
2041.53 1.39 PE L348 MATMUL ps<-hT_m,wg_f 128*128 128x416 bf16 x7
```

The assumption that sets the upper end fell, that POOL takes 4.2 us to describe a large request and that nothing moves before: both requests are issued in 1.8 us, and the first packets of the load start 2.2 to 3.3 us behind the first request on the eight cores. The lower end counted 8.4 us as bytes, but that was POOL's time for sixteen small requests (0.53 us each), so it bounded POOL and not the bytes. That the mean came out near 10.8 does not bear its reasoning out. The cold start was 1.7 us on core 5 (4.52 for the pair) in place of 2.2, and 2.0 in the mean of the cores.

**Between the halves, last loop, tail (-52.0, -24.3).** The tail is 8.10 (8.4 expected), the table's wait 1.26 (1.3). The slack in the last loop, expected at 0.11 us, shows in the rows of tiles 14 and 15:

```profile
2502.11 0.69 DVE L2097 TENSOR_TENSOR x_x<-ps,x_x 128x512 f32<-128x512 f32 x1 [0.42 <-PE ps L2088]
...
2503.91 0.19 ACT L2138 ACTIVATION_READ_ACCUMULATOR njunk_m<-x_x 128x1 f32 x1
2504.01 0.19 ACT L2150 ACTIVATE fs_f<-fs_f 128x1 f32<-128x1 f32 x1
...
2505.76 0.68 DVE L2097 TENSOR_TENSOR x_x<-ps,x_x 128x512 f32<-128x512 f32 x1
...
2506.86 0.69 DVE L2097 TENSOR_TENSOR x_x<-ps,x_x 128x512 f32<-128x512 f32 x1 [0.41 <-PE ps L2088]
```

The addition of the next half is over 4.33 us after this half was visible (2502.11 to 2506.44), wanted at 4.47: 0.14. Run 7 gives about 0.16 in another way. The 52.7 us of run 6 hold the overlap and the old order of the squares together.

**Why the total fits better than the terms.** For one core the terms gave 571.4 us from the first projection matmul to the end (2520.3 less 1948.85). Core 5 took 567.1: the load 3.75 less, the cold start 0.5, norm and tail 0.3 each, 0.5 the other way in gate/up, hand-overs and down. It started its projection 3.8 us later than the slowest core did before, which nearly cancels this, and that was no part of the argument: such a start on another core is chance. In the mean of the cores the load took 2.4 less and the projection 1.0 less than their terms. The mean saving per core, 125.2, agrees with the predicted 125.1 by a like accident: the core that the prediction started from took 3.9 us more than the mean core before (696.6 to 692.7), and the terms were 3.9 us too high against the mean core after (571.4 to 567.5).

**The other rivals.** Large requests do not load slower (run 1), and with this the rival that ends on the slower side goes too: no gate matmul waits for weights behind the first group. The clock was not taken back: on core 5 it was 0.99 to 1.00 in all four passes, and 1.00 on all eight cores in the second gate/up pass. The rule of the Trainium skill, "TensorE: Matmul & The Clock Gate", section "Seeing it yourself", of a limit of 13/16 when several cores of a die run dense matmuls, does not hold for these 474.6 us of this execution. The estimate by the Trainium skill, "DMA: Bandwidth & Descriptors", section "Anatomy of one DMA — SWDGE (gpsimd) path", of about 4.4 us for both requests together, is further off than the 13 us from the rows: 9.3 to 11.3 were measured, from POOL's first request to the first gate matmul. The direction of its objection, under 13, was right.

## What to carry to other kernels

When blocks of unequal width rotate through few buffers, look at the narrowest: its successor waits for a chain that the wide blocks hide. Equal widths or one more buffer each cure that, and one of them is enough; a shorter chain (0.56 us in place of 1.25) makes it smaller. When a stage is emptied so that the next can follow, check what its idle time was hiding: here the first weights, 9 to 11 us. Issuing the loads ahead of the barrier and letting the first blocks run between the last transposes gave back 17.6 us per core (567.5 to 549.9), with the cold start, which the kernel before had as well.

## What was not expected of the hardware

A request of 1024 rows costs POOL 0.90 us to issue and one of 1408 rows 1.08, beside 0.53 for one of 128 rows [rows 6, 7]. A line through 0.53 and 0.90 gives an estimate of 0.48 us for any request: nearly all of a small one and half of a large one. The same two requests took 9.25 to 11.34 us to be usable on eight cores in one execution, and 9.3 to 13.2 in run 7; what sets this was not tried. The cold pair cost 1.3 to 2.7 us (mean 2.4) on the eight cores after the 7.4 us of run 8, and 1.6 to 2.5 (mean 2.0) after the longer pause of the changed kernel; the cores of one execution differ by more than these two means, so no effect of the pause's length can be read from them.
